# Two tokens per step in the S5 recurrence of a two-block network on one Trainium2 core

## The edit

A step of the recurrence takes two tokens: with x(2k) = lam^2 x(2k-2) + B u(2k) + lam B u(2k-1), one chunk of 128 steps holds all even tokens. The odd outputs are C lam x(2k) plus (C B) u(2k+1). So there are four groups instead of eight, no carry on GpSimd, and new matrices: lam B (VectorE, six operations, then 32 transposing matmuls), C lam (VectorE, six operations), C B (32 matmuls), all made during the `w_in` stage and copied by ScalarE. A second copy of B is loaded for it (0.5 MB). Of the 16 later modulation slabs, eight are in the S5 stage (two per group), four in the middle of the gated-delta stage as before, and four in levels 1 to 4 of its inversion. The two small gate products move from the end of the `w_in` stage to ahead of its first two slabs.

```diff
@@ cols_pe
+            gates_pe(pe, 0)
             one(n0 // 2, 0, act0)
+            gates_pe(pe, 1)
             one(n0 // 2, 1)
-            with pe.Fori(n0 // 2 + 1, n1 // 2) as i:
+            with pe.Fori(n0 // 2 + 1, n1 // 2 - 1) as i:
                 one(i, 0)
                 one(i, 1)
+            s5_pairs_pe(pe)
+            one(n1 // 2 - 1, 0)
+            one(n1 // 2 - 1, 1)
@@
-        ADA_OF_GROUP = [(0, 1), (2,), (3, 4), (5,), (6, 7), (8,), (9, 10), (11,)]
-        ADA_S5 = 12
+        ADA_OF_GROUP = [(0, 1), (2, 3), (4, 5), (6, 7)]
+        ADA_S5 = 8
@@
+        def s5_bl_dve(dve, done):
+            dve.wait_ge(S("s5_b_loaded"), 32)
+            lr, li = bc(lamr_s, 32), bc(lami_s, 32)
+            dve.tensor_tensor(bl_re, bt_re, lr, ALU.mult)
+            done(dve.tensor_tensor(bm1, bt_im, li, ALU.mult))
+            dve.tensor_tensor(bl_im, bt_im, lr, ALU.mult)
+            done(dve.tensor_tensor(bm2, bt_re, li, ALU.mult))
+            dve.tensor_tensor(bl_re, bl_re, bm1, ALU.subtract)
+            dve.tensor_tensor(bl_im, bl_im, bm2, ALU.add).then_inc(S("s5_dve"), 1)
...
+        def s5_pairs_pe(pe):
+            pe.wait_ge(S("s5_dve"), S5_DVE["s5_cl"][0])
+            for i, bl in enumerate((bl_re, bl_im)):
+                for m in range(CS5):
+                    for gg in range(4):
+                        pe.matmul(psum[32 * gg:32 * gg + 32, i, m * P:(m + 1) * P], bl[:, 4 * m + gg, :], ident, start=True, stop=True)
+            for m in range(CS5):
+                for i, (bt, cx) in enumerate(((bt_re, cx_re), (bt_im, cx_nim))):
+                    for gg in range(4):
+                        j = 4 * m + gg
+                        last = pe.matmul(psum[32 * gg:32 * gg + 32, 2, 32 * m:32 * m + 32], bt[:, j, :], cx[:, j, :], start=i == 0, stop=i == 1)
+            last.then_inc(S("s5_pairs_raw"), 1)
@@ w_in_dve
                 next_lo(dve, "w_in", j, 10)
-                if j == 1:
-                    s5_c_dve(dve, done)
+                if j < 3:
+                    (s5_bl_dve, s5_c_dve, s5_cl_dve)[j](dve, done)
@@ s5_pe
-                for i, b in enumerate((b_re, b_im)):
+                for i in range(2):
                     for gg in range(4):
                         r = slice(32 * gg, 32 * gg + 32)
-                        last = pe.matmul(s5_in(i)[:, gg, :], b[r, m, :], u[r, m, c * P:(c + 1) * P], start=True, stop=True)
+                        pe.matmul(s5_in(i)[:, gg, :], b_rows[i][r, m, :], u[r, m, 0:T:2], start=True, stop=False)
+                    for gg in range(4):
+                        r = slice(32 * gg, 32 * gg + 32)
+                        last = pe.matmul(s5_in(i)[:, gg, 1:], lb_rows[i][r, m, :], u[r, m, 1:T - 1:2], start=False, stop=True)
...
-            for g, (c, m) in enumerate(S5_GROUPS):
-                ada_pe(pe, ADA_FIRST + ADA_OF_GROUP[g][0])
-                if g < 7:
-                    bu(g + 1)
-                for i in ADA_OF_GROUP[g][1:]:
+            for m in range(CS5):
+                ada_pe(pe, ADA_FIRST + ADA_OF_GROUP[m][0])
+                if m < CS5 - 1:
+                    bu(m + 1)
+                for i in ADA_OF_GROUP[m][1:]:
                     ada_pe(pe, ADA_FIRST + i)
...
+                even, odd = s5_y(m)[:, 0:P], s5_y(m)[:, P:T]
+                for y, cxs in ((even, (cx_re, cx_re, cx_nim, cx_nim)), (odd, (cl_re, cl_re, cl_nim, cl_nim))):
+                    if y is odd:
+                        pe.matmul(odd, cb_blocks[:, m, :], u[:, m, 1:T:2], start=True, stop=False)
+                    for i, (cx, q) in enumerate(zip(cxs, (q1, q2, q3, q4))):
+                        for gg in range(4):
+                            last = pe.matmul(y[32 * gg:32 * gg + 32, :], cx[:, 4 * m + gg, :], q[:, gg, :], start=y is even and i == 0, stop=i == 3)
@@ s5_dve, for each group
-                if c:
-                    dve.wait_ge(S("s5_pool"), S5_POOL["carry"][m])
-                    dve.tensor_tensor(p1[:, :, 0], p1[:, :, 0], carry_re[:, js], ALU.add)
-                    done(dve.tensor_tensor(p3[:, :, 0], p3[:, :, 0], carry_im[:, js], ALU.add))
...
-                for i in ADA_OF_GROUP[g]:
+                for i in ADA_OF_GROUP[m]:
                     ada_dve(dve, done, ADA_FIRST + i)
-                if g > CS5:
+                if m:
                     s5_yd_dve(dve, m - 1)
@@ gdn_pe, the inversion's levels
+                if lv in INV_ADA:
+                    ada_pe(pe, INV_ADA[lv])
```

More of the change, by code:

```diff
@@ L87, in constants @@
     return mats, np.ascontiguousarray(alibi.astype(np.float32)), first
-S5_ACT = {"c_act": (1,), "s5_step": (2,), "s5_rad": (3,), "s5_turn": (4, 5)}
-S5_DVE = {"half": (1,), "s5_lr": (2,), "s5_angle": (3,), "turn_pow": (4, 5, 6, 7, 8, 9, 10), "table_im": (11, 12), "s5_c": (13,),
-          "s5_last": (14, 15, 16, 17)}
+S5_ACT = {"c_act": (1,), "s5_step": (2,), "s5_rad": (3,), "s5_turn": (4, 5), "rad_rows": (6,), "s5_pairs": (7, 8, 9, 10, 11, 12)}
+S5_DVE = {"half": (1,), "s5_lr": (2,), "s5_angle": (3,), "turn_pow": (4, 5, 6, 7, 8, 9, 10), "table_im": (11, 12), "s5_bl": (13,), "s5_c": (14,),
+          "s5_cl": (15,)}
 TABLE_SHARED = 5
-S5_POOL = {"table": (2, 4, 6, 8, 10, 11, 12), "carry": (13, 14, 15, 16)}
+S5_POOL = {"table": (2, 4, 6, 8, 10, 11, 12), "pair_of_u": (13,)}
 GDN_ACT = {"gate_exp": (1, 2, 3), "gate_ln": (4,), "eg": (5,), "egc": (6,), "tail_exp": (7,), "decay_exp": (8,), "kc_read": (9,), "vn_read": (10, 12), "state_read": (11,), "gdn_sq": (13,), "gdn_of": (14,)}
@@ L291, in build @@
         act_lo_f = nc.alloc_sbuf_tensor_at("act_lo_f", [P, KD * T], F32, offset=act_lo_at)
+        h_at = (nc.sbuf_base + 31) // 32 * 32
         h_hi = sb("h_hi", [P, 2, T], F32R)
         h_lo = sb("h_lo", [P, 2, T], F32R)
+        h_f = nc.alloc_sbuf_tensor_at("h_f", [P, 4 * T], F32, offset=h_at)
         gain_row = sb("gain_row", [P, D])[:]
@@ L303, in build @@
         first = sb("first", [P, PER_GROUP + N_GROUPS + N_GROUPS * N_GROUPS])
-        small = sb("small", [P, 640])
+        small = sb("small", [P, 704])
         half = sb("half", [P, 8])
@@ L1198, in build @@
         step_s, lr_s, rad_s, th_s, k_s, red_s, sin_s, cos_s, den_s, ca_s, cb_s, tmp_s = (tiny(16) for _ in range(12))
+        rad2_s, lamr_s, lami_s = (tiny(16) for _ in range(3))
         pw = gain_row[:, 0:384]
@@ L1297, in turn_pow @@
             return (cos_s, sin_s) if lv == 0 else (pw[:, 32 * lv:32 * lv + 16], pw[:, 32 * lv + 16:32 * lv + 32])
-        step_re, step_im, last_re, last_im, carry_re, carry_im, pw_a, pw_b = (pw[:, 256 + 16 * i:272 + 16 * i] for i in range(8))
+        pw_a, pw_b = (pw[:, 256 + 16 * i:272 + 16 * i] for i in range(2))
         cx_re = col("c_re", 0, 512).rearrange("p (j h) -> p j h", j=S5_TILES)
@@ L1344, in s5_param_dve @@
                 dve.wait_ge(S("s5_dve"), S5_DVE["turn_pow"][lv - 1])
[L1345 to L1349, removed]
+            dve.tensor_tensor(rad2_s, rad_s, rad_s, ALU.mult)
+            dve.tensor_tensor(lami_s, rad_s, sin_s, ALU.mult)
+            done(dve.tensor_tensor(lamr_s, rad_s, cos_s, ALU.mult))
+            done(dve.tensor_scalar(ca_s, lamr_s, 1.0, None, ALU.subtract))
             done(dve.tensor_tensor(den_s, lre, lre, ALU.mult))
@@ L1354, in s5_param_dve @@
             done(dve.tensor_tensor(tmp_s, ca_s, lre, ALU.mult))
-            done(dve.tensor_tensor(k_s, cb_s, lim, ALU.mult))
+            done(dve.tensor_tensor(k_s, lami_s, lim, ALU.mult))
             done(dve.tensor_tensor(k_s, k_s, tmp_s, ALU.add))
-            done(dve.tensor_tensor(tmp_s, cb_s, lre, ALU.mult))
+            done(dve.tensor_tensor(tmp_s, lami_s, lre, ALU.mult))
             done(dve.tensor_tensor(cb_s, ca_s, lim, ALU.mult))
@@ L1366, in table_part @@
             m1, m2 = (arena[:, at0 + 1024 * i:at0 + 1024 * i + 16 * d].rearrange("p (j t) -> p j t", j=16) for i in range(2))
-            w_re, w_im = turn_pow(lv)
+            w_re, w_im = turn_pow(lv + 1)
             src, dst = slice(0, d), slice(d, 2 * d)
@@ L1378, in s5_tables_pool @@
             for lv in range(7):
+                pool.wait_ge(S("s5_dve"), S5_DVE["turn_pow"][lv])
                 if lv:
-                    pool.wait_ge(S("s5_dve"), S5_DVE["turn_pow"][lv - 1])
                     pool.wait_ge(S("s5_pool"), S5_POOL["table"][lv - 1])
@@ L1402, in s5_c_dve @@
             dve.scalar_tensor_tensor(cx_nim, cx_nim, -1.0, m1, ALU.mult, ALU.subtract).then_inc(S("s5_dve"), 1)
[L1404 to L1414, removed]
+            dve.wait_ge(S("s5_dve"), S5_DVE["s5_c"][0])
@@ new lines, in state_view @@
+        def state_view(ap):
+            return ap.rearrange("p (j c) -> p j c", j=S5_TILES)
+        bt_re, bt_im, bm1, bm2 = (state_view(arena[:, 14336 + 512 * i:14848 + 512 * i]) for i in range(4))
+        bl_re, bl_im = state_view(scratch[:, 3584:4096]), state_view(gain_row[:, 512:1024])
+        cl_re, cl_nim = state_view(h_f[:, 0:512]), state_view(h_f[:, 512:1024])
+        def s5_bl_dve(dve, done):
[7 more added lines that the diff above has]
```

(141 more changed lines are left out.)

## The program it belongs to

```python
mod = c_act @ w_ada[l] + b_ada[l]
sh1, sc1, gt1, sh2, sc2, gt2 = jnp.split(mod, N_MOD, axis=-1)
a_in = modulate(rmsnorm(h, norm1_g[l]), sh1, sc1)
...
def s5_mixer(u, lam_re, lam_im, log_step, b_re, b_im, c_re, c_im, d_skip, w_glu, b_glu):
    ...
    lam_bar = jnp.exp(lam * step)
    b_bar = ((lam_bar - 1.0) / lam)[..., None] * b_c
    bu = lax.complex(jnp.einsum('gph,blgh->blgp', b_bar.real, ug),
                     jnp.einsum('gph,blgh->blgp', b_bar.imag, ug))
    a = jnp.broadcast_to(lam_bar, bu.shape)
    _, states = lax.associative_scan(_linear_recurrence_combine, (a, bu), axis=1)
    y = jnp.einsum('ghp,blgp->blgh', c_c, states).real.reshape(bsz, seq, D_S5)
    y = y + d_skip.astype(f32) * u32
    y = jax.nn.gelu(y)
    y = y * jax.nn.sigmoid(y @ w_glu.astype(f32) + b_glu.astype(f32))
```

## The kernel as it stood

| what | value |
|---|---|
| time, median of 3 runs (lowest, highest) | 2753.52 us (2751.76, 2754.14) |
| the profiled execution: its time, its span | 2760.38 us, 2758.6 us |
| PE / DVE / ACT / POOL busy over the span | 95% / 64% / 45% / 5% |
| `w_in` stage, 50 to 110.4 us: PE / DVE / ACT busy | 59.6 / 44.9 / 27.2 us of 60.4 |
| chain of work that ended last | PE 87%, DVE 8%, ACT 2%, issue 1%, DMA 1% |

### Profiler output for the unedited kernel

The page is one execution under the profiler, slowest core; times in us unless marked ns, Lnnn a source line. Parts: engine busy times, 40 slices in busy tenths (PEclk is TensorE's granted clock), DMA queues, the critical chain, the costliest instruction groups (busy, mean ns, idle before and its releaser), DMA issues.

```text
span 2758.6 us, 34434 instructions
## 1 busy us (share of the span) xinstructions
PE 2628.2 (95%) x14122; PEld 2221.4 (81%) x14122; DVE 1758.5 (64%) x1934; ACT 1247.0 (45%) x1581; POOL 136.8 (5%) x227
## 2 busy tenths in 40 slices
PE   7979889999899989999999999999889999997998
PEld 6859778888788877888888888888878888886887
DVE  5795487776656555666666666565565666656665
ACT  3302346565534454444445445344554444445443
POOL 4010000000000101001000000000010010010000
PEclk9989889999999999999999999999999999998999
DMA  8541168887555435646544655554446555453652
GB/s 259 169 152 47 56 228 295 284 306 278 202 181 194 168 130 182 208 160 238 189 168 159 207 187 195 187 194 151 155 138 212 185 185 196 159 169 132 204 183 92
DMA packets 331049, 509.29 MB, mean 185 GB/s; under 512 B 14880, under 2 KB 258624, under 8 KB 330896
## 3 DMA queue, kind: packets, MB, share of 16 engines
q1 hardware_dynamic: 324528, 484.17, 51.4%
q0 software_dynamic: 5792, 20.78, 2.2%
q10 hardware_dynamic: 576, 2.20, 0.2%
HBM read 506.04 MB, written 1.05 MB: 184 GB/s over the span
## 4 chain that ended last, share of the span: by engine, by line
PE 87%; DVE 8%; ACT 2%; issue 1%; DMA 1%; POOL 0%; DVEq 0%; POOLq 0%; SPq 0%; ACTq 0%
PE psum L425 19%; PE psum L426 19%; PE psum L427 19%; PE psum L814 15%; PE psum L815 8%; PE psum L1255 2%; DVE raw_r L412 1%; DMA raw<-in_w_ada 1%; PE psum L1672 0%; PE psum L828 0%; PE psum L1656 0%; PE psum L582 0%; DVE wlo L412 0%; DVE small L2545 0%; PE psum L1751 0%
## 5 line engine op out<-in xcount | busy, mean ns | idle before, releaser
L412 DVE TENSOR_TENSOR raw_r<-raw,whi 128x2048 fp32r<-128x2048 f32 x185 | 421.4, 2289 | 162.8 <-ACT whi L404 162.2
L404 ACT ACTIVATE whi<-raw 128x2048 fp32r<-128x2048 f32 x185 | 350.4, 1906 | 8.6 <-DMA raw<-in_w_up 6.3
L412 DVE TENSOR_TENSOR place_lo<-arena,place_hi 128x2048 fp32r<-128x2048 f32 x107 | 244.0, 2288 | 94.8 <-ACT place_hi L404 94.8
L815 PE MATMUL psum<-act_both,place_lo 128*128 128x256 f32 x944 | 264.1, 280 | 0.0
L902 ACT ACTIVATE scratch<-scratch 128x256 f32<-128x256 f32 x112 | 46.8, 418 | 462.7 <-DVE scratch L978 462.7
L814 PE MATMUL psum<-act_both,place_hi 128*128 128x512 f32 x704 | 247.9, 392 | 0.0
L814 PE MATMUL psum<-act_both,whi 128*128 128x512 f32 x640 | 228.4, 398 | 0.0
L404 ACT ACTIVATE place_hi<-arena 128x2048 fp32r<-128x2048 f32 x107 | 202.5, 1904 | 1.7 <-DMA arena<-in_ff_w_in 1.7
L815 PEld LDWEIGHTS psum<-act_both,place_lo 128*128 128x128 f32 x944 | 177.8, 188 | 2.4
L815 PE MATMUL psum<-act_both,raw_r 128*128 128x256 f32 x640 | 179.6, 281 | 0.0
L412 DVE TENSOR_TENSOR wlo<-wlo_f,wlo 128x2048 fp32r<-128x2048 f32 x61 | 139.6, 2288 | 56.4 <-ACT wlo L404 55.7
(11 more groups left out here) (543 smaller groups left out, 6198.1 us busy)
## 6 DMA issues: line engine op xcount, KB each, us to landing
arena<-in_ff_w_in SPq DMA_DIRECT2D x182, 512.0 KB, 4.9
raw<-in_ff_w_in SPq DMA_DIRECT2D x126, 512.0 KB, 4.7
arena<-in_ff_w_out SPq DMA_DIRECT2D x88, 512.0 KB, 4.5
raw<-in_ff_w_out SPq DMA_DIRECT2D x68, 512.0 KB, 4.5
wlo_f<-in_ff_w_in SPq DMA_DIRECT2D x44, 512.0 KB, 4.7
raw<-in_w_ada SPq DMA_DIRECT2D x20, 1024.0 KB, 5.4
raw<-in_w_gate SPq DMA_DIRECT2D x35, 512.0 KB, 3.9
raw<-in_w_up SPq DMA_DIRECT2D x35, 512.0 KB, 5.2
```

The source lines that it names most:

```text
L404: act.activation(hi, loaded, ACT.Copy).then_inc(S("slab_hi"), 1)
L412: dve.tensor_tensor(lo, loaded, hi.bitcast(F32), ALU.subtract).then_inc(S("slab_lo"), 1)
L815: last = pe.matmul(both[:, 0, :], lo[:, c, g, cs], act_hi[:, k, :], start=False, stop=k == KD - 1)
```

## Timing with the edit

New time over old: 0.9954, so close to no change.

The changed kernel takes 2742.53 us (median of 5, 2738.55 to 2743.16) against 2754.14 us for the kernel before on the same chip (median of 5, 2751.76 to 2755.08): ratio 0.9954, 95% interval 0.9940 to 0.9969, so 8.5 to 16.5 us faster.

A forecast was written before the change was run, and what follows sets the result against it. VectorE was taken to bound the S5 stage, TensorE the stages taking over work. Terms of -39, +14, +10 and +1 us summed to -14 us: 2739.5 us predicted, between 2730 and 2749; faster by over 0.2% at 0.83.

The forecast's parts named there:

- a sum of four terms: Whole kernel: -39 us in S5, +14 in the inversion, +10 in w_in, +1 in the gated-delta stage, giving -14 us.
- the stage would become TensorE-bound, and take 51 us: S5 stage: halved groups leave TensorE as the bound; with the first slab's wait the stage takes 51 us, 39 saved.
- 11.3 us a group: S5 stage: TensorE's time per group from two modulation slabs, doubled outputs and doubled inputs, against VectorE's 10.5 us.
- four slabs in the inversion: Inversion: TensorE is busy 39.8 of 43 us, so four slabs at 3.6 us each add 14 us.
- the forecast's last term: Gated-delta stage: longer modulation outputs add 1 us.
- its three terms: w_in stage: gate products about 3 us, 64 pair matmuls about 4, TensorE held up about 3; 10 us in all.
- The gate products: w_in stage: 4.2 us hidden behind a slab load at its end; ahead of the slabs they cost about 3 us.
- The 64 pair matmuls: w_in stage: they add about 4 us, priced like the outputs.
- The wait for VectorE's preparation: w_in stage: six more VectorE operations for lam B and six for C lam hold TensorE up for about 3 us.
- only 0.2 us of slack of VectorE per slab: w_in stage: VectorE's spare time per slab, given as why its added operations hold TensorE up.

## Afterwards

### Why the prediction was right

Forecast were 2739.5 us, 14 us less than before, by a sum of four terms; measured are 2742.53 us, 11.6 us less, and a ratio of 0.9954 (0.9940 to 0.9969).

**The main cause of the gain is that the S5 stage was bound by VectorE, and the change halves VectorE's work there.** The stage fell from 90.2 to 51.0 us and VectorE's busy time in it from 80.0 to 40.9 us. With the new recurrence and its preparation but still twelve modulation slabs in the stage, it took 66.2 us, so 24 of the 39 us are the recurrence's; the other 15 left with the four slabs that moved to the inversion, and nearly all of them came back there. That kernel took 0.9965 of before (0.9952 to 0.9977) as a whole; the new placement of the slabs alone, with the old recurrence, made it slower (1.0023, 1.0014 to 1.0033).

**That the stage would become TensorE-bound, and take 51 us, was right; the second in part by luck.** TensorE waits for VectorE 0.7 us in the whole stage, where it waited 19.8 us before, and with a third slab in every group its round grew from 10.9 to 14.3 us. The forecast wrote 11.3 us a group, but its terms (two slabs of 3.7, outputs 2.2, inputs 1.3) add up to 10.9, and TensorE's round measured 10.86: slabs 7.3, outputs 2.0, inputs 1.1, and 0.4 for the C B product that the forecast had no term for. What filled the stage up to 51 us was the first slab: behind its 9.2 us wait for the load it took 5.7 us at a granted clock of 0.64, 2 us more than the others:

```profile
131.09 5.73 PE L1263 MATMUL psum<-raw,small 128*128 128x256 f32 x16 [9.16 <-DMA raw<-in_w_ada]
```

**That four slabs in the inversion cost about 14 us was right.** Moving them there made everything from S5's end to behind the inversion 13.9 us longer with the old recurrence and 13.8 us with the new one, and 0.5 us of each is the forecast's last term, the longer modulation outputs in the gated-delta stage, put at 1 us. TensorE was busy in the inversion for 39.8 of 43 us before, so little hides the slabs. Since they are not hidden in the changed S5 stage either (15.2 us), moving them is not shown to change the total: with all twelve slabs in S5 the kernel took 0.9965 of before, the changed kernel 0.9954 (0.9940 to 0.9969), in overlapping intervals.

**The w_in stage was forecast 10 us longer and became 9.8 us longer in one trace and 12.9 us in the other.** The 10 hit because its three terms erred in opposite ways. The gate products, forecast 3 us, cost 4.8 us when they were moved alone in the old kernel (one trace), so this term was too small. The 64 pair matmuls, forecast 4 us, took 2.5 us, as this timeline of the changed kernel shows:

```profile
106.58 1.08 PE L1474 MATMUL psum<-mats,scratch 128*32 128x128 f32 x32
107.48 1.06 PE L1474 MATMUL psum<-mats,gain_row 128*32 128x128 f32 x32
108.36 0.74 PE L1479 MATMUL psum<-cols,arena 128*32 128x32 f32 x64
```

From 106.58 us to the next slab's first product at 109.03 are 2.45 us. This term was mis-sized: I priced all 64 like the output products, 16 in 1.08 us, and the 32 with only 32 columns took 0.67 us (108.36 to 109.03) instead of 2. The wait for VectorE's preparation, forecast 3 us, was 3.2 us. When the six operations for C lam were moved behind the last slab's split, the wait moved with them (2.9 us) and the time stayed at 2742.53 us. The reason given for this term, only 0.2 us of slack of VectorE per slab, was read from the later slabs: in the kernel before VectorE was idle for 4.5 and 3.5 us ahead of the third and the fourth slab's split, and in the changed kernel it is still idle for 6.4 us ahead of the third. So the added work has no room late in the stage; that it has none anywhere isn't shown.

**What the sum left out is the clock.** Two effects of opposite sign lie there. The stretch from S5's last skip term to the last product of the gate of S5 took 13.7 us at a granted clock of 0.64 before, after TensorE had waited 6.4 us for the last group's states; now it takes 10.5 us at 0.84, after a wait of 0.7 us, with the same products. That is a gain of 3.2 us that I didn't count. Windows of before, then of the changed kernel:

```profile
205.90:219.60 13.70, 13.70 (x80) 13.70 (x81) 6.60 (x17) 7.58 (x12) 0.00 (x0) 0.64 0.00 1
```

```profile
176.60:187.10 10.50, 10.50 (x78) 10.50 (x78) 6.54 (x17) 7.58 (x12) 0.00 (x0) 0.84 0.07 25
```

Against it, the new 3.2 us wait in the w_in stage sometimes drops the clock to the lower of its two levels (1.2 instead of 2.4 GHz): with the kernel unchanged, one trace shows 1.00 behind it and another 0.62, and 2.6 us are lost there. The Trainium skill, on its page "TensorE: Matmul & The Clock Gate" (section "What's actually happening"), says that the activity window behind the gate is free-running and that the place of a transition therefore varies. By that rule the same wait can cost nothing in one execution and some us in another, and these two traces agree. At the first mark behind the inversion the two traces stand 18.8 and 12.0 us ahead of before; the timed difference of 11.6 us lies at the lower end of that, and the sum of 14 us between them.

What stays open is where the traces' larger lead went in the timed runs. From that mark to the end of the span seven traces took 2464.4 to 2473.5 us with the same instructions (before 2473.3; the changed kernel 2470.4 and 2467.5; before with only the gate products moved 2464.4). This spread in the untouched rest is as large as most terms of the sum, and nothing here explains it.

### What to carry to other kernels

Price a transformation that halves one engine's work by the stage's next bound, not by what is removed: with the same twelve slabs in it the S5 stage fell by 24 us, while VectorE's busy time in it fell by 36. Filler work that had been half hidden behind the old bound costs its full price afterwards, in either of the two places tried. Preparation moved into a busy stage is priced by the engine's idle time at the very slabs where it is put: at both places tried it came out as a wait of about 3 us, while 6.4 us of idle time earlier in the stage stayed unused. A sum whose terms err in opposite ways hits by luck, so check the terms and not only the total. Judge a gain of half a per cent by timed runs, since two traces of one kernel differed by 4 us in span.

### What the runs showed of the hardware

- A wait of 3.2 us on TensorE was followed by the full clock in one trace and by a mean granted clock of 0.62 over the next 6.5 us in another trace of the same kernel. The second trace lost 2.6 us behind it. At another place of the same two traces the same waits of 0.8 and 0.5 us were followed once by a run of small products in 2.3 us and a slab in 3.7 us, once by the same products in 3.2 us and the slab in 6.0 us.
- The 32 products of 32 columns with outputs in four different quarters of the partitions took 0.67 us together (108.36 to 109.03 us), 21 ns each; 16 products of 128 columns in the same arrangement took 0.9 us (106.58 to 107.48 us), 56 ns each.
- With every second token as the moving operand the input products show no extra cost: a group's 16 products on such strided operands took 1.1 us (147.62 to 148.74 us), where 8 products on contiguous ones took 0.66 us.
